# Gated linear attention as one block: chunks alternate in row and column groups, a ring of seven states, samples interleaved

**Profile.** The page is one execution under the profiler, slowest core; times in us unless marked ns, Lnnn a source line. Parts: engine busy times, 40 slices in busy tenths (PEclk is TensorE's granted clock), DMA queues, the critical chain, the costliest instruction groups (busy, mean ns, idle before and its releaser), DMA issues. The chain is left out here.

```text
span 1987.3 us, 31678 instructions
## 1 busy us (share of the span) xinstructions
PE 1867.3 (94%) x13042; PEld 1706.4 (86%) x13042; DVE 1018.4 (51%) x1750; ACT 703.5 (35%) x1433; POOL 372.0 (19%) x533
## 2 busy tenths in 40 slices
PE   8997998998999999998999979699898999999997
PEld 8995655597999999998899978556698999999997
DVE  6563553256766664226646223327464766665324
ACT  4642442235433332215336320124233533333213
POOL 0110321022322220110100010126212222221110
PEclk9995998898999999998999987668698999999998
DMA  5211640031322222222222230100232222222231
GB/s 195 65 33 32 204 140 23 1 95 38 94 83 85 86 78 77 86 89 67 75 86 80 83 127 1 48 17 1 101 91 79 64 86 80 80 86 80 80 88 64
DMA packets 52050, 152.42 MB, mean 77 GB/s; under 512 B 7090, under 2 KB 18802, under 8 KB 51266
## 3 DMA queue, kind: packets, MB, share of 16 engines
q1 hardware_dynamic: 51906, 150.40, 23.6%
HBM read 138.12 MB, written 16.39 MB: 78 GB/s over the span
## 5 line engine op out<-in xcount | busy, mean ns | idle before, releaser
L769 PE MATMUL ps<-x_high,w_high 128*128 128x288 f32 x2288 | 689.4, 301 | 25.7 <-DVE x_low L1437 14.9
L770 PE MATMUL ps<-x_low,w_high 128*128 128x288 f32 x2288 | 680.5, 297 | 0.0
L771 PE MATMUL ps<-x_high,w_low 128*128 128x288 f32 x2288 | 678.3, 296 | 0.0
L769 PEld LDWEIGHTS ps<-x_high,w_high 128*128 128x128 f32 x2288 | 434.2, 190 | 34.6 <-DVE x_low L1437 21.5
L771 PEld LDWEIGHTS ps<-x_high,w_low 128*128 128x128 f32 x2288 | 436.3, 191 | 0.0
L770 PEld LDWEIGHTS ps<-x_low,w_high 128*128 128x128 f32 x2288 | 435.2, 190 | 0.3
L746 DVE TENSOR_TENSOR w_low<-w_raw_ahead,w_high 128x1024 fp32r<-128x1024 f32 (+1 forms) x128 | 154.2, 1206 | 224.0 <-ACT w_high L741 223.9
L741 ACT ACTIVATE w_high<-w_raw_ahead 128x1024 fp32r<-128x1024 f32 (+1 forms) x128 | 130.7, 1022 | 245.0 <-PE ps L771 218.4
L769 PE MATMUL ps<-g_high,w_high 128*128 128x288 f32 x704 | 209.0, 297 | 1.7 <-ACT ub L878 1.7
L771 PE MATMUL ps<-g_high,w_low 128*128 128x288 f32 x704 | 209.5, 298 | 0.0
L770 PE MATMUL ps<-g_low,w_high 128*128 128x288 f32 x704 | 208.4, 296 | 0.0
(11 more groups left out here) (424 smaller groups left out, 2694.8 us busy)
## 6 DMA issues: line engine op xcount, KB each, us to landing
w_raw_ahead<-in_w_up SPq DMA_DIRECT2D x44, 512.0 KB, 3.6
w_raw<-in_w_up SPq DMA_DIRECT2D x44, 512.0 KB, 3.6
w_raw_ahead<-in_w_odd SPq DMA_DIRECT2D x36, 512.0 KB, 3.3
w_raw<-in_w_even SPq DMA_DIRECT2D x19, 512.0 KB, 3.5
w_raw_ahead<-in_w_down SPq DMA_DIRECT2D x16, 512.0 KB, 3.5
w_raw<-in_w_down SPq DMA_DIRECT2D x16, 512.0 KB, 3.5
ptok<-in_cache_tok SPq DMA_DIRECT2D x32, 192.0 KB, 2.5
w_raw_ahead<-in_w_mix SPq DMA_DIRECT2D x16, 384.0 KB, 3.2
```

The costliest lines, as they stand in the source:

```text
L769: pe.matmul(out, self.high[:, s, at, :], high(k)[:, cols], start=(k == 0), stop=False)
L770: pe.matmul(out, self.high[:, s, at, :], low(k)[:, cols], start=False, stop=False)
L771: return pe.matmul(out, self.low[:, s, at, :], high(k)[:, cols], start=False, stop=(k == kt - 1))
```

**Timings so far.**

| what | value |
| --- | --- |
| median of 3 runs | 1988.06 us (1985.86 to 1989.74) |
| span of the profiled execution | 1987.3 us |
| TensorE (PE) busy | 1867.3 us, 94% |
| VectorE (DVE) busy | 1018.4 us, 51% |
| ScalarE (ACT) busy | 703.5 us, 35% |
| GpSimd (POOL) busy | 372.0 us, 19% |
| load of s_s (2048 KB), issue to landing | 8.7 us |
| load of hs_s (4096 KB), issue to landing | 13.9 us |

**Task.**

```python
def gla_scan(q, k, v, log_alpha, s0):
    ...                                   # chunks of l = 32 tokens (8 for a sample)
    b = jnp.cumsum(la, axis=2)
    qe = q * jnp.exp(b)
    ke = k * jnp.exp(-b)
    att = jnp.where(causal, jnp.einsum('bclhk,bcshk->bchls', qe, ke), 0.0)
    o_intra = jnp.einsum('bchls,bcshv->bclhv', att, v)
    b_end = b[:, :, -1]
    kv_chunk = jnp.einsum('bclhk,bclhv->bchkv', k * jnp.exp(b_end[:, :, None] - b), v)

    def step(s, inp):
        dec, kvc = inp
        return dec[..., None] * s + kvc, s

    s_final, s_prev = lax.scan(step, s0, (jnp.exp(b_end).swapaxes(0, 1), kv_chunk.swapaxes(0, 1)))
    o_inter = jnp.einsum('bclhk,cbhkv->bclhv', qe, s_prev)
    o = (o_intra + o_inter).reshape(B, c * l, H, V)[:, :T]
    return o, s_final

def odd_mixer(...):
    ...
    o, gla_s = gla_scan(q, k, v, log_alpha, gla_s0.astype(F32))
    o = rms_norm(o, gla_norm_w).reshape(B, T, GLA_HEADS * GLA_DV) * jax.nn.silu(gg.astype(F32))
```

**Change tried.** The two GLA blocks become one. The transposes of k, their evictions (all on ScalarE) and the chunk loop run without a barrier between them. Two chunks' state products are issued in turn, head by head, so that neighbouring matmuls use different rows of the array; the reads of a tile's four states are issued the same way, so that neighbours write different output partitions. The prompt states lie in a ring of seven, so a state stays readable while later ones are formed. The samples' masked queries and keys are all prepared by GpSimd at the start; their reads are spread over the prompt tiles, GpSimd decays their states, and VectorE adds the products, four before and four among the closing normalisations. The samples' states lie in space that stays taken into the SSD, and the SSD loads its own states (`hs_s`) at its start. In the diff removed lines are left out, since they stand above.

```diff
--- before.py
+++ after.py
@@ -2188,197 +2188,232 @@
             s.done(dve.tensor_copy(self.per[0:NS, 4], v[0:NS, 4]))
...
+def gla(net, c, small, decays, vtok, qk, s_st):
     nc, io = net.nc, net.io
     H = 4
     NC = TP // GCH
+    RING = 7
     cum, dec = decays.cum, decays.dec
+    ss = s_st.enter_context(net.buf("s_s", [P, NB, H, P], F32, net.dense_at + 69632 - 16384))
     with ExitStack() as st:
         sb = lambda n, s: st.enter_context(net.buf(n, s))
...
+        o_tok, kdt, qm, squares = sb("o_tok", [P, TT, 512]), sb("kdt", [P, TT, 512]), sb("qm", [P, NB, H, NS]), sb("squares", [P, H, P])
+        sp_, kdm, ssq = sb("s_p", [P, RING, H, P]), [sb("kdm", [NS, NB // 2, 512]) for _ in range(2)], sb("ssq", [P, TT, H])
+        ke = cum
         q, k, gg = qk[:, 0:4, :], qk[:, 4:8, :], qk[:, 8:12, :]
         o = [o_tok[:, tt, :] for tt in range(TT)]
...
+        att = [split_free(k[:, i, 0:512], h=H, n=P) for i in range(4)]
+        (state_landed, k_turned, k_kept, scored, masked, o_intra, o_inter, s_inter, o_kept, kv_done, kvs_done, kv_used, kdm_done, qm_zeroed, qm_done,
+         s_decayed) = (net.sem(n) for n in (
+             "state_landed", "k_turned", "k_kept", "scored", "masked", "o_intra", "o_inter", "s_inter", "o_kept", "kv_done", "kvs_done", "kv_used",
+             "kdm_done", "qm_zeroed", "qm_done", "s_decayed"))
+        zeroed, squared, normed, meaned, root, turned, rms_used, order = (
+            net.sem(n) for n in ("zeroed", "squared", "normed", "meaned", "root", "turned", "rms_used", "order"))
+        A, O, OS, KV = 0, (1, 2), 3, (4, 5, 6, 7)
+        K_TURN, O_TURN = (1, 2, 3, 0, 1), (0, 1, 2, 3, 0)
+        ORDER = (0, 1, 4, 2, 3)
+        o_bank = (O[0], O[1], O[0], O[1], OS)
         with nc.Block() as block:
             @block.tensor
             def _(pe):
...
+                def turn_k(tt):
                     cols, m = tok(tt)
...
+                    if tt == 4:
+                        pe.wait_ge(k_kept, 1)
                     for h in range(H):
...
+                        mm = pe.transpose(net.ps[0:m, K_TURN[tt], P * h:P * h + P], k[:, h, cols], net.ident[:])
+                    mm.then_inc(k_turned, 1)
+                def scores(i):
+                    tt = ORDER[i]
+                    cols, m = tok(tt)
+                    if i:
+                        pe.wait_ge(masked, i)
+                    for h in range(H):
+                        mm = pe.matmul(net.ps[0:m, A, P * h:P * h + m], ke[:, h, cols], q[:, h, cols], start=True, stop=True)
                     mm.then_inc(scored, 1)
...
+                def new_kv(tt, pair):
+                    pe.wait_ge(k_kept, tt + 1)
+                    if tt:
+                        pe.wait_ge(kv_used, 4 * (tt - 1) + 2 * pair + 2)
                     for h in range(H):
...
+                        for ch in (2 * pair, 2 * pair + 1):
+                            rows = slice(GCH * ch, GCH * ch + GCH)
+                            mm = pe.matmul(net.ps[:, KV[ch], P * h:P * h + P], kdt[rows, tt, P * h:P * h + P], vtok[rows, tt, P * h:P * h + P],
+                                           start=True, stop=True)
                     mm.then_inc(kv_done, 1)
...
+                def intra(tt):
+                    _, m = tok(tt)
+                    pe.wait_ge(masked, ORDER.index(tt) + 1)
+                    if tt in (2, 3):
                         pe.wait_ge(o_kept, tt - 1)
                     for h in range(H):
...
+                        mm = pe.matmul(net.ps[0:m, o_bank[tt], P * h:P * h + P], att[tt % 4][0:m, h, 0:m], vtok[0:m, tt, P * h:P * h + P],
+                                       start=(h == 0), stop=False, skip_group_check=True)
+                    mm.then_inc(o_intra, 1)
+                def inter(tt):
+                    cols, _ = tok(tt)
+                    pe.wait_ge(kv_used, 4 * tt + 3)
+                    for h in range(H):
+                        for ch in range(4):
+                            lo = GCH * ch
+                            mm = pe.matmul(net.ps[lo:lo + GCH, o_bank[tt], P * h:P * h + P], q[:, h, cols.start + lo:cols.start + lo + GCH],
+                                           sp_[:, (4 * tt + ch) % RING, h, :], start=False, stop=(h == H - 1), skip_group_check=True)
+                    mm.then_inc(o_inter, 1)
+                def sample_inter(b):
+                    if b == 0:
+                        pe.wait_ge(qm_done, NB)
+                        pe.wait_ge(state_landed, 16)
+                    for h in range(H):
+                        mm = pe.matmul(net.ps[0:NS, OS, P * h:P * h + P], qm[:, b, h, :], ss[:, b, h, :],
+                                       start=False, stop=(h == H - 1 and b == NB - 1), skip_group_check=True)
+                    mm.then_inc(s_inter, 1)
+                def sample_kv(b):
+                    pe.wait_ge(kdm_done, b + 1)
+                    pe.wait_ge(kv_used, 13 + b)
+                    for h in range(H):
+                        mm = pe.matmul(net.ps[:, KV[b % 4], P * h:P * h + P], kdm[b // 4][:, b % 4, P * h:P * h + P], vtok[0:NS, 4, P * h:P * h + P],
+                                       start=True, stop=True)
+                    mm.then_inc(kvs_done, 1)
+                for tt in range(4):
+                    turn_k(tt)
+                new_kv(0, 0)
+                new_kv(0, 1)
+                turn_k(4)
+                pe.wait_ge(k_kept, TT)
+                scores(0)
+                scores(1)
+                intra(0)
+                pe.wait_ge(zeroed, 1)
+                for tt in range(4):
+                    if tt == 0:
+                        scores(2)
+                        intra(1)
+                    elif tt == 1:
+                        scores(3)
+                        intra(4)
+                        for b in range(2):
+                            sample_inter(b)
+                    elif tt == 2:
+                        scores(4)
+                        for b in range(2, 5):
+                            sample_inter(b)
+                    else:
+                        for b in range(5, NB):
+                            sample_inter(b)
+                    if tt < 3:
+                        new_kv(tt + 1, 0)
+                    inter(tt)
+                    if tt < 3:
+                        new_kv(tt + 1, 1)
+                    if tt in (1, 2):
+                        intra(tt + 1)
+                for b in range(NB):
+                    sample_kv(b)
                 for tt in range(TT):
                     cols, m = tok(tt)
                     pe.wait_ge(normed, tt + 1)
                     if tt == 4:
                         pe.wait_ge(rms_used, 1)
                     for h in range(H):
...
+                        mm = pe.transpose(net.ps[:, O_TURN[tt], P * h:P * h + m], o[tt][0:m, P * h:P * h + P], net.ident[0:m, 0:m])
                     mm.then_inc(turned, 1)
             @block.scalar
             def _(act):
                 for tt in range(TT):
+                    _, m = tok(tt)
+                    act.wait_ge(k_turned, tt + 1)
+                    act.activation(kdt[0:m, tt, :], net.ps[0:m, K_TURN[tt], :], ACT.Copy).then_inc(k_kept, 1)
+                for tt in range(TT):
                     cols, m = tok(tt)
...
+                    if tt < 4:
+                        act.wait_ge(o_inter, tt + 1)
+                    else:
+                        act.wait_ge(s_inter, NB)
                     if tt:
                         act.wait_ge(squared, tt)
                     for h in range(H):
...
+                        ins = act.activation(squares[0:m, h, :], net.ps[0:m, o_bank[tt], P * h:P * h + P], ACT.Square, accum_out=ssq[0:m, tt, h:h + 1])
                     ins.then_inc(squared, 1)
...
+                    act.activation(o[tt][0:m], net.ps[0:m, o_bank[tt], :], ACT.Copy).then_inc(o_kept, 1)
                 act.wait_ge(meaned, 1)
                 act.activation(ssq[:, 0:4], ssq[:, 0:4], ACT.Sqrt)
                 act.activation(ssq[0:NS, 4], ssq[0:NS, 4], ACT.Sqrt).then_inc(root, 1)
             @block.gpsimd
             def _(pool):
+                pool.memset(qm[:], 0.0).then_inc(qm_zeroed, 1)
+                pool.wait_ge(qm_zeroed, 1)
                 for b in range(NB):
...
+                    pool.tensor_copy(qm[:, b, :, TS * b:TS * b + TS], q[:, :, TP + TS * b:TP + TS * b + TS]).then_inc(qm_done, 1)
+                pool.wait_ge(k_kept, TT)
+                for b in range(NB):
+                    pool.tensor_scalar(kdm[b // 4][:, b % 4, :], kdt[0:NS, 4, :], c["of_b"][0:NS, b:b + 1], 1.0, ALU.mult, ALU.mult).then_inc(kdm_done, 1)
+                for b in range(NB):
+                    pool.wait_ge(s_inter, b + 1)
+                    pool.tensor_tensor(ss[:, b], ss[:, b], dec[:, :, NC + b:NC + b + 1].broadcast_to([P, H, P]), ALU.mult).then_inc(s_decayed, 1)
             @block.vector
             def _(dve):
                 link = Chain(dve, order)
...
```

(123 more changed lines are left out.)

10 lines of the change are left out of this document (removed).

**After the run.** The kernel now needs 2.9% less time.

The changed kernel took 1929.78 us (median of 4 runs, 1923.87 to 1935.67), the one before 1988.9 us beside it. The ratio is 0.9712, with a 95% interval of 0.9687 to 0.9737: 59 us less. The profiled execution of the changed kernel took 1935.67 us, with a span of 1933.5 us.

A forecast was written before the change was run, and what follows sets the result against it. TensorE was taken to bound the linear-attention stretch where the change acts. Gains 6 + 17 + 10 less 9 given back make 24 us; a higher clock adds some 8: 32 us less, 1956 us, range 1934 to 1976 us.

The forecast's parts named there:

- The wait at the start: Old first block's end: TensorE goes on once the first tile is evicted, not when the state lands; about 6 us less.
- The overlap: Chunk loop: neighbouring matmuls of state products and reads lie in other row or column groups; an estimated 17 us less.
- The samples: Samples' stretch, busy 20.66 of 28.00 us: the samples no longer wait in steps; about 10 us less.
- Given back: Closing steps: eight VectorE state additions, about 4 us; later hs_s load and perhaps longer slow clock, 5 us; 9 us more.
- A higher clock: Part of the chunk loop: a higher TensorE clock, since the first idle gap is shorter; some 8 us less.
- way to the other side: Chunk loop: shorter matmul bursts keep clock 0.50, groups overlap little; loop over 25 us more, kernel about 1995 us; slower 0.05.

**Why the forecast had the direction right and the size wrong.**

The measured gain is 59 us (1988.9 to 1929.8 us; a single later execution gave 51 us against the runs beside it) where 32 us was forecast, and 1929.8 us lies 4 us below the range, which began at 1934 us. The linear attention took 114.6 us before, and 51.2 and 56.0 us in two traces of the changed kernel. The second of them, 58.6 us less, is used below, as its clock was low at the entry like that of the four variants of it that were run. The main cause is the order in which TensorE gets its matmuls: with the state products and the reads of the old states put back in turn, chunk by chunk, and all else left as changed, the stretch took 77.4 us, 21.4 us more. The wait for the samples' states at the start, put back alone, cost 6.5 us. The other parts are read from rows of the traces and were not tested by a run of their own: the samples, about 17 us; a shorter time at half clock in the prompt's part, about 11 us by an estimate; and the closing steps, 3.4 us. That makes some 59 us.

The forecast missed by 27 us. About 12 us of that lie in what it expected to be given back, 7 us in the samples, 4 us in the overlap and 3 us in the clock.

- **The wait at the start, 6 us forecast.** Right. A wait for the same transfer, put back into the changed kernel, cost 6.5 us in the stretch.
- **The overlap, 17 us forecast.** Too small. The forecast took it from matmuls that alternate between two column halves (0.66 us for eight records against 1.06 us). The products do alternate between two row groups and went from 1.08 to 0.55 us a chunk, but the reads alternate between four column groups and went from 0.99 to 0.25 us a chunk. At full clock that is 16 x 0.53 + 16 x 0.74 = 20 us. The run with products and reads in turn gave 21.4 us: 18.8 us in the loop at full clock, where it put back twelve products and sixteen reads, and the rest at the entry at half clock. The Trainium skill, "TensorEngine Tiling (Array Packing)", section "Theoretical Speedup", puts it at up to 2x where a small dimension is 64 or less and up to 4x at 32 or less. By that the trace agrees for the reads, four times 0.99 us over 1.01 us being 3.9; products in two of the four row groups at a time gave 2.0.
- **The samples, 10 us forecast.** Too small. Only the idle time was counted, 7.3 us in the row that the forecast read, taken as 10 us. Before, five of the eight samples' products waited 1.45 us each for VectorE and GpSimd, 7.2 us idle in 29.0 us, and the clock was 0.59 there, so most of the matmuls ran at half speed as well. Now the reads lie in the loop and the products come in one row, with a clock of 1.00 in both: the reads take 7.4 us and the products 8.0 us, against 29.0 us and 3.3 us of the first three products, which stood ahead of that. That the clock stayed up because the waits are gone is likely, but no run took the waits away alone.
- **Given back, 9 us forecast.** This is the step that failed outright; on balance nothing was given back. Of the eight additions to the states on VectorE, the first four fall under the square root and TensorE's last products. Three of the others come after these products, 0.6 us each, where TensorE waits for VectorE; they cost up to 1.8 us, by an estimate from these rows. Still the closing, from the last sample matmul to the next part, went from 12.2 to 8.8 us, since the last tile is already squared and copied by then. The load of the state-space states, now issued at that part's start, landed after 14.4 us, hardly later than the 13.9 us of before, though a store of 2 MB had been issued 2.5 us ahead of it. TensorE reached its first use 2.8 us later, after the matmuls of the exponentials at a clock of 0.50. That is luck in part: at full clock it would have had to wait some 5 us, by an estimate from the 15.6 us that these matmuls took. Behind the stretch the second trace took 0.4 us longer than the kernel before. The first took 6.0 us longer, with a clock of 0.54 in a part some 85 us later that ran at 0.94 in the second; no run ties that to the load.
- **A higher clock, 8 us forecast because the first idle gap is shorter.** The size is near by luck; the reason was not borne out. The kernel before with that wait alone removed took 1985.4 us (0.9962, interval 0.9936 to 0.9987), about 7.5 us less, of which 6.1 us are the shorter gap itself; its loop still ran its first 16 us at a clock of 0.60. TensorE's clock fell to 0.50 at the entry of the changed kernel in the second trace and not in the first, with no such gap in either. What differs is how long it lasts: 35 us of the prompt's part at half clock before, about 13 us in the second trace of the changed kernel, so about (35 - 13) / 2 = 11 us. With a gap of 6.6 us put back, the changed kernel was also back at full clock some 13 us after it. Why the loop before stayed low for so long was not settled. With the wait removed, the low clock took some 13 us of its loop, in one trace.

The forecast's way to the other side, a clock of 0.50 throughout the loop with little overlap, did not come: of the changed kernel's loop, 23 us ran at 1.00 in both traces.

What stays open: when the heads of a chunk are issued together, and the chunks behind one another, the stretch lost only 9.9 us and not 21.4 us. So about half of what the order gives comes from not changing between products and reads at every chunk. Whether that half is overlap where one chunk's matmuls meet the next, or a cost of each change between products and reads, was not separated. Rows of the same traces speak for the overlap: 24 records of samples' reads (64 columns) in one row, without a change of kind, took 2.77 us at full clock, 0.92 us for eight, which leaves little for the change in the 0.99 us of a lone chunk's reads.

**What to carry to other kernels.**

Small matmuls that use a part of the array's rows or columns should be issued so that neighbours lie in different parts: four heads in each of four column groups took 1.01 us for sixteen matmuls, against 2.39 us chunk by chunk in one row and 3.96 us when each chunk's four stood between products. Reads of a recurrence's states can be put in that order only if several states stay readable at a time, which takes a ring of them. A step that has TensorE waiting a microsecond at a time can cost twice, for the wait and for a lower clock in the work around it: with waits of 1.45 us, five times over, the samples' 29.0 us ran at 0.59. Price both.

**What the runs showed of the hardware.**

- The clock at the entry is not fixed by the program. Before the linear attention TensorE pauses for about 2.2 us. In five of the eight traces the granted clock fell to 1.2 GHz within the next few microseconds; in the other three it did not, or fell only in the long gap. The same program took 51.2 us in one trace and 56.0 us in the other, and 4.6 us of the difference lie in its entry, at 1.00 in the one and mostly at 0.50 in the other.
- Half clock can outlast much busy time: in the kernel before TensorE was busy for 34.12 of 35.00 us at 0.50 before the clock came back.
- The overlap holds for 32-bit matmuls: sixteen of them in four column groups took 1.01 us at 2.4 GHz, about as long as four in one column group between matmuls of another kind, 0.99 us.
